# Prompts' row tiles behind the output projection: two groups of four, 12 dense products between them, and the residual sums on GpSimd

## The edit

For the prompts the eight gated tiles, their norms, `ub`, `ada2`, pooling and `w1` evictions are written out in one explicit order on VectorE and on ScalarE. VectorE drains all eight output tiles before the first `ub` bank. The residual sum of each tile goes to GpSimd, in its program behind the load of `ada` tile 10 and ahead of the loads of `ada` tile 11 and of `w1`. Tiles 4 to 7 take both norms after the `ub` evictions; TensorE has 12 products of `w1` between the two groups of transposes instead of 8. The store of the pooled samples moves ahead of the stores of tiles 4 to 7. The places of `keep` move. The samples keep their order.

```diff
-           **{("w1", max(3 * b - 27, b - 3)): (b,) for b in range(11, 31)}, ("w1", 64): (31,)}
+           **{("w1", 3 * b - 21): (b,) for b in range(11, 29)}, ("w1", 64): (29, 30, 31)}
...
-J_BEGIN = (list(range(8)), [0, 1, 2, 3, 8, 9, 10, 11])
-J_LAG = (0, 1)
-J_MOD = (7, 10)
-W1_FIRST = (8, 16)
+J_BEGIN = [0, 1, 2, 3, 8, 9, 10, 11]
+J_LAG = 1
+J_MOD = 10
+W1_FIRST = (12, 16)
...
-        t += [((hf, "w1", w), dr.w1[w], 4096) for w in ((4, 5, 0, 1, 2, 3, 6, 7) if hf == 0 else range(8))]
+        t += [((hf, "w1", w), dr.w1[w], 4096) for w in ((4, 5, 6, 0, 1, 2, 3, 7) if hf == 0 else range(8))]
...
-    first = (range(16, 24), range(16))[hf]
+    first = (range(16, 28), range(16))[hf]
...
             for tb in range(8):
+                if hf == 0 and tb == 4:
+                    e.wait_ge(*free_at("pool", 1, 15))
+                    ld(dr.pbs, pbT[1][:], pbs_out)
                 e.wait_ge(x1_made, 8 * hf + tb + 1)
                 ld(dr.x1s[1024 * hf + 128 * tb:1024 * hf + 128 * tb + 128, :], xj[hf][tb][:], x1_out[tb])
-            if hf == 0:
-                e.wait_ge(*free_at("pool", 1, 15))
-                ld(dr.pbs, pbT[1][:], pbs_out)
...
+        def add_out(hf, lo, hi):
+
+            for tb in range(lo, hi):
+                for w in range(2):
+                    e.wait_ge(*free_at("out", hf, 2 * tb + w))
+                e.wait_ge(xa1_made, 8 * hf + tb + 1)
+                e.tensor_tensor(out=xj[hf][tb][:], in0=xj[hf][tb][:], in1=tmpr[hf][tb % 2][:], op=ALU.add).then_inc(r_made, 1)
+
...
+            if i == tile_no["ada", 10]:
+                add_out(0, 0, 8)
```

ScalarE's new order:

```diff
+            def j_prompts():
+                sd("J1", 0, 0)
+                keep(("J", 0))
+                sd("J1", 0, 1)
+                sd("J1", 0, 2)
+                sd("J2", 0, 0)
+                normed_j(0)
+                sd("J2", 0, 1)
+                normed_j(1)
+                sd("J2", 0, 2)
+                sd("J1", 0, 3)
+                normed_j(2)
+                sd("J2", 0, 3)
+                normed_j(3)
+                sd("J1", 0, 4)
+                e.wait_ge(mod_made, 2)
+                modulated("J", 0, 0, h2T[0], sc2p, sh2)
+                sd("J1", 0, 5)
+                pooling(1)
+                e.wait_ge(r_made, 8)
+                w1_squared(0, 1)
+                sd("J2", 0, 4)
+                w1_squared(1, 3)
+                sd("J1", 0, 6)
+                w1_squared(3, 4)
+                sd("J2", 0, 5)
+                w1_squared(4, 5)
+                normed_j(4)
+                sd("J1", 0, 7)
+                w1_squared(5, 8)
+                sd("J2", 0, 6)
+                normed_j(5)
+                w1_squared(8, 10)
+                sd("J2", 0, 7)
+                w1_squared(10, 11)
+                normed_j(6)
+                w1_squared(11, 12)
+                normed_j(7)
```

VectorE's new order (`stats1`, `affine1`, `stats2` are the old operations under names; the sum at L1853 is gone):

```diff
+            def j_prompts():
+                gated_out(0)
+                gated_out(1)
+                stats1(0)
+                gated_out(2)
+                stats1(1)
+                scales("J1", 0, 0)
+                gated_out(3)
+                affine1(0)
+                stats1(2)
+                gated_out(4)
+                stats2(0)
+                scales("J1", 0, 1)
+                gated_out(5)
+                affine1(1)
+                scales("J2", 0, 0)
+                gated_out(6)
+                stats2(1)
+                scales("J1", 0, 2)
+                affine1(2)
+                gated_out(7)
+                scales("J2", 0, 1)
+                stats2(2)
+                stats1(3)
+                ub(1, 0, 1)
+                scales("J2", 0, 2)
+                scales("J1", 0, 3)
+                affine1(3)
+                ub(1, 1, 3)
+                stats2(3)
+                ub(1, 3, 6)
+                scales("J2", 0, 3)
+                ub(1, 6, 8)
+                ada2(6)
+                ada2(7)
+                gates(1)
+                stats1(4)
+                stats1(5)
+                scales("J1", 0, 4)
+                affine1(4)
+                pooling(1)
+                stats2(4)
+                scales("J1", 0, 5)
+                affine1(5)
+                stats1(6)
+                stats2(5)
+                scales("J2", 0, 4)
+                stats1(7)
+                scales("J1", 0, 6)
+                affine1(6)
+                stats2(6)
+                scales("J2", 0, 5)
+                scales("J1", 0, 7)
+                affine1(7)
+                stats2(7)
+                scales("J2", 0, 6)
+                scales("J2", 0, 7)
```

More of the change, by code:

```diff
@@ L819, in pool @@
         add_bias(1, xj, gb1, 0, gb1_in, 32, xa1_made, 0, 8)
[L821 to L829, removed]
+        add_out(1, 0, 2)
         load_to(tile_no[1, "w1", 0] + 1)
-        add_out(2, 4)
+        add_out(1, 2, 4)
         load_to(tile_no[1, "w1", 4] + 1)
-        add_out(4, 8)
+        add_out(1, 4, 8)
         load_to(tile_no[1, "w2", 3] + 1)
@@ L1466, in act, with normed_j, w1_squared @@
                     sd("F", 0, 4 + (2, 4, 7, 10).index(it))
-            begin, lag = J_BEGIN[hf], J_LAG[hf]
+            begin, lag = J_BEGIN, J_LAG
+            def normed_j(tb):
+                e.wait_ge(x1_out[tb], 16 * (hf + 1))
+                normed("J2", hf, tb, xj[hf][tb])
+            def w1_squared(lo, hi):
+                for it in range(lo, hi):
+                    w1(hf, it)
+                    squared(hf, it)
+            def j_prompts():
[36 more added lines that the diff above has]
+                normed_j(7)
             def j_step(s):
@@ L1474, in j_step @@
                 if s - lag - 3 in begin:
[L1475 to L1478, removed]
+                    normed_j(begin.index(s - lag - 3))
+                if s == J_MOD:
                     e.wait_ge(mod_made, 2)
                     modulated("J", hf, 0, h2T[hf], sc2p, sh2)
[L1481 to L1487, removed]
+                if J_MOD < s <= J_MOD + W1_FIRST[hf] // 4:
+                    w1_squared(4 * (s - J_MOD) - 4, 4 * (s - J_MOD))
             for p in range(16):
@@ L1503, in act @@
                     j_step(p - 9)
-            for s in range(5 * hf, begin[7] + lag + 4):
-                j_step(s)
+            if hf == 0:
+                j_prompts()
+            else:
+                for s in range(5, begin[7] + lag + 4):
+                    j_step(s)
             modulated("J", hf, 1, h2T[hf], sc2p, sh2)
@@ L1836, in dve, with gated_out @@
                     last_tiles(it)
-            begin, lag = J_BEGIN[hf], J_LAG[hf]
+            begin, lag = J_BEGIN, J_LAG
+            def gated_out(tb):
+                tr = tmpr[hf][tb % 2]
+                if tb >= 2:
+                    e.wait_ge(r_made, 8 * hf + tb - 1)
+                for w in range(2):
+                    c = slice(512 * w, 512 * w + 512)
+                    b = got("out", hf, 2 * tb + w)
+                    evicted(e.tensor_tensor(out=tr[:, c], in0=b[:], in1=gate1[hf][:, c], op=ALU.mult), "out", hf, 2 * tb + w)
@@ new lines, in stats1, with affine1, stats2 @@
+            def stats1(tb):
+                e.wait_ge(r_made, 8 * hf + tb + 1)
+                stats("J1", hf, tb, xj[hf][tb])
+            def affine1(tb):
+                if tb == 0:
+                    e.wait_ge(ln1_in, 16 * (hf + 1))
+                affine("J1", hf, tb, xj[hf][tb], ln1[hf][:, 0, :], ln1[hf][:, 1, :], 16 * hf + tb + 1, x1_made)
+            def stats2(tb):
+                e.wait_ge(x1_made, 8 * hf + tb + 1)
+                stats("J2", hf, tb, xj[hf][tb])
+            def j_prompts():
[55 more added lines that the diff above has]
+                scales("J2", 0, 7)
@@ L1839, in j_step @@
             def j_step(s):
                 if s in begin:
[L1841 to L1853, removed]
+                    gated_out(begin.index(s))
                 if s - lag in begin:
-                    tb = begin.index(s - lag)
-                    e.wait_ge(r_made, 8 * hf + tb + 1)
@@ L1857, in j_step @@
-                    stats("J1", hf, tb, xj[hf][tb])
+                    stats1(begin.index(s - lag))
                 if s - lag - 1 in begin:
@@ L1860, in j_step @@
                 if s - lag - 2 in begin:
[L1861 to L1867, removed]
+                    affine1(begin.index(s - lag - 2))
+                    stats2(begin.index(s - lag - 2))
                 if s - lag - 3 in begin:
                     scales("J2", hf, begin.index(s - lag - 3))
[L1870 to L1875, removed]
             tm = tmpf[hf]
```

## The program it belongs to

```python
merged = jax.nn.sigmoid(g_a) * ya + jax.nn.sigmoid(g_b) * yb
tm = merged @ lp['w_out'] + lp['b_out']
x = layer_norm(DEEPNORM_ALPHA * x + mod[:, 2] * tm, lp['ln1_g'], lp['ln1_b'])
h2 = layer_norm(x) * (1.0 + mod[:, 4]) + mod[:, 3]
f = jnp.square(jax.nn.relu(h2 @ lp['w_mlp1'] + lp['b_mlp1'])) @ lp['w_mlp2'] + lp['b_mlp2']
x = layer_norm(DEEPNORM_ALPHA * x + mod[:, 5] * f, lp['ln2_g'], lp['ln2_b'])
```

## Where the time went without the edit

| | |
|---|---|
| median of 3 timed runs | 1256.02 us (1253.23 to 1260.52) |
| the profiled execution's own time | 1255.63 us |
| its span on the slowest core (core 6) | 1254.5 us |
| spans of the eight cores | 1231.2 to 1254.5 us |
| PE busy | 1007.4 us (80%) |
| DVE busy | 758.8 us (60%) |
| ACT busy | 504.3 us (40%) |
| POOL busy | 293.2 us (23%) |

### Profiler output for the unedited kernel

One profiled execution on the slowest core, in us unless ns is written; L12 is line 12 of the kernel. 1 busy time (PEld: TensorE's weight loads), 2 busy tenths in 40 slices (PEclk: granted clock), 3 DMA queues, 4 the chain that ended last, 5 costly groups with the idle time before them and its releaser, 6 DMA issues.

```text
span 1254.5 us, 20786 instructions; the slowest of 8 cores (1231.2 to 1254.5 us)
## 1 busy us (share of the span) xinstructions
PE 1007.4 (80%) x6573; PEld 518.0 (41%) x6666; DVE 758.8 (60%) x1580; ACT 504.3 (40%) x725; POOL 293.2 (23%) x308
## 2 busy tenths in 40 slices
PE   0397259196799997579998959989998888999996
PEld 0354144064444443244443535434443434444443
DVE  7897589913278889967777101566337762462277
ACT  4376478534342321278883101134214475330000
POOL 2487358801002410000005000001054200033000
PEclk9999669689899999899998979989999989999998
DMA  8995757999887688567645387599955516634524
GB/s 209 193 249 158 127 107 194 186 256 260 182 162 137 101 148 197 123 163 120 133 80 159 83 162 166 115 227 192 219 130 106 130 67 166 120 68 118 101 51 84
DMA packets 90731, 186.53 MB, mean 149 GB/s; under 512 B 48320, under 2 KB 54272, under 8 KB 82176
## 3 DMA queue, kind: packets, MB, share of 16 engines
q0 software_dynamic: 15936, 78.42, 37.7%
q1 hardware_dynamic: 58400, 92.94, 26.5%
q10 hardware_dynamic: 16288, 13.83, 3.5%
HBM read 219.29 MB, written 40.08 MB: 207 GB/s over the span
## 4 chain that ended last, share of the span: by engine, by line
PE 40%; DVE 23%; DMA 11%; issue 10%; SPq 7%; ACT 3%; POOL 3%; DVEq 1%; ACTq 0%; POOLq 0%
PE psum L877 15%; PE psum L1174 12%; SPq L515 7%; PE psum L1163 4%; DVE T1S L1797 4%; DMA RS<-st 3%; DVE T1S L1794 3%; POOL W0R L767 2%; DVE RS L1801 2%; PE psum L871 2%; DMA v<-YgS 2%; DVE T2S L1795 2%; DMA yout<-xf 2%; PE psum L971 1%; PE psum L962 1%
## 5 line engine op out<-in xcount | busy, mean ns | idle before, releaser
L877 PE MATMUL psum<-h2T,wring 128*128 128x512 bf16 x1003 | 222.2, 381 | 9.4 <-ACT h2T L1212 8.4
L1174 PE MATMUL psum<-wring,hid 128*128 128x512 bf16 x749 | 167.9, 383 | 9.1 <-ACT hid L1437 4.5
L877 PEld LDWEIGHTS psum<-h2T,wring 128*128 128x128 bf16 x1024 | 100.4, 98 | 130.3 <-issue 11.7
L1936 DVE TENSOR_TENSOR rl<-psum,gate 128x512 f32<-128x512 f32 x32 | 22.1, 692 | 159.3 <-PE psum L1174 148.6
L1174 PEld LDWEIGHTS psum<-wring,hid 128*128 128x128 bf16 x768 | 75.1, 99 | 99.3 <-issue 12.2
L1450 ACT ACTIVATE rl<-psum,bias 128x512 f32<-128x512 f32 x128 | 87.2, 683 | 68.6 <-PE psum L877 63.0
L732 POOL DMA_DIRECT2D wring<-w x32 | 17.1, 535 | 375.8 <-PE psum L877 232.6
L877 PE MATMUL psum<-hTP,wring 128*128 128x512 bf16 x372 | 86.2, 384 | 3.3 <-ACT ZS L1194 2.0
L1918 DVE TENSOR_TENSOR hid<-rl 128x512 bf16<-128x512 f32 x48 | 41.8, 883 | 57.5 <-ACT rl L1450 57.5
L1797 DVE TENSOR_TENSOR T1S<-T1S,T2S 128x128 f32<-128x128 f32 x128 | 56.3, 440 | 13.4
L1496 ACT ACTIVATE sig<-psum,bias 128x512 f32<-128x512 f32 x32 | 22.0, 687 | 99.4 <-PE psum L877 87.7
(11 more groups left out here) (237 smaller groups left out, 1946.0 us busy)
## 6 DMA issues: line engine op xcount, KB each, us to landing
wring<-w POOLq DMA_DIRECT2D x32, 1024.0 KB, 10.4
wring<-w_ada POOLq DMA_DIRECT2D x12, 1024.0 KB, 16.0
xsl<-xin SPq DMA_DIRECT2D x16, 512.0 KB, 11.8
xj<-xin SPq DMA_DIRECT2D x128, 64.0 KB, 2.3
x1s<-xj SPq DMA_DIRECT2D x16, 512.0 KB, 3.8
xf<-x1s SPq DMA_DIRECT2D x16, 512.0 KB, 9.4
yout<-xf SPq DMA_DIRECT2D x124, 64.0 KB, 22.7
wy<-WYb ACTq DMA_DIRECT2D x16, 256.0 KB, 3.8
```

The costliest lines, as they stand in the source:

```text
L877: t = e.matmul(b[:], lhsT=wv[:, k, cols], rhs=rhs[:, k, ts], start=(k == 0), stop=(k == nk - 1))
L1174: t = e.matmul(b[:], lhsT=hid[:, 8 * ks + k, tb * 128:(tb + 1) * 128], rhs=wv[:, k, :], start=(ks == 0 and k == 0), stop=(ks == 3 and k == 7))
```

## Timing with the edit

New time over old: 0.9956, so close to no change.

| | before | after |
|---|---|---|
| median of 21 runs each | 1257.27 us | 1251.64 us |
| after / before | | 0.9956 (95% interval 0.9940 to 0.9972) |
| profiled execution, slowest core's span | 1254.5 us (core 6) | 1251.1 us (core 7) |

The change makes the kernel 0.4% faster, some 5.5 us (1257.27 x 0.0044). The forecast was 19 us. The ratio leaves out runs in which one die ran at a lower clock.

The account below looks back on a forecast made before the run. VectorE was taken to bound the stage behind the prompts' output projection; with w2 beginning near 652 instead of 672 us and all moving together, 1256 - 19 = 1237 us, 8 times in 10 between 1226 and 1249 us.

Parts of the forecast that it names:

- VectorE bounded the stage: Stage behind the prompts' output projection, 496 to 512 us: VectorE busy 14.22 of 16 us, TensorE only 7.82.
- Pooling with its transposes: TensorE behind ada2: first transposes at 510 us, pooling to 523 us.
- 12 products of w1: TensorE between pooling and the second transposes: 1.73 us each, ending at 544 us.
- the other 52 products: Rest of w1 on TensorE after the second transposes: 89.7 us, so w1 could end at 645 instead of 667.4 us.
- the first transposes at 510 us: TensorE, after ub ends near 503 instead of 525 us and late weight loads cost some 5 us at ada2.
- a wait for ada tile 11: TensorE at ada2: GpSimd's sums hold its next weight loads back by about 8 us, costing TensorE some 5 us.
- The second transposes at 548 us: TensorE within w1, waiting for tile 7's store: 548 instead of 563.4 us.
- GpSimd keeps pace; all tiles drained by 493 us: Eight sums of 1.23 us leave VectorE; GpSimd's of 2.35 us keep pace; tiles drained by about 493 us.
- The recurrence limits w1: Recurrence starts near 548 instead of 557.0 us, 1.39 us a step; w2 begins near 652 instead of 672 us.
- The end of the recurrence, put at 665 us: VectorE's recurrence ends near 665 us, still ahead of its first use, some 30 us into w2.
- From there all moves together: From the start of w2 on, everything shifts equally; a microsecond or two may go to transfers.
- The way to the other side: Recurrence copies, its late end and late loads stall ScalarE and TensorE through w1, clock drops: 1262 us; slower 0.05.

## Looking back

### Why the prediction was wrong

The change was forecast to shorten the kernel by 19 us, from 1256 to 1237 us. It shortened it by 0.44% (0.28% to 0.60%), some 5.5 us. The direction was right, the size was not. The main cause: the forecast gave no time to the stores of row tiles 3 and 4, and with 1 MB weight loads under way beside them these took 10 to 14 us instead of some 3, so that TensorE's first transposes came 9.7 us later than forecast and the second ones 13.6 us.

- **Held.** VectorE bounded the stage, since each pair of `ub` products waited for a bank that the next gated tile had to drain. The change runs the eight products in one piece of 13.98 us, ending 41.6 us behind the start of the output projection instead of 64.7. Pooling with its transposes took 13.1 us (13 forecast), 12 products of w1 20.88 us (20.8), and the other 52 products 89.95 us (89.7).
- **The step that failed: the first transposes at 510 us.** That is 49 us behind the start; they stand at 58.7 us, and at 70.1 us before. The forecast priced a wait for ada tile 11 (5 us; it was 6.9 us on average) and took it that tile 3 would be ready by then. But ScalarE's second norm writes over the tile that is being stored, so it waits for the store, and the store took 13.20 us on the slowest core and 10.1 to 13.6 us over the eight, as GpSimd's weight loads fill the same 16 transfer engines (90.0% of their time on the slowest core). Before, it left while the last of the earlier loads was landing, took 2.6 to 6.2 us, and ScalarE did not wait for it. This is the main cause of the small gain: with two loads issued ahead of GpSimd's last two sums and the next three held until tile 3's store had landed, the store took 2.6 to 3.0 us on all eight cores, the first transposes moved from 58.7 to 53.1 us and the start of w2 from 201.7 to 197.4 us; with three loads merely issued earlier and none held, the store still took 12.1 to 13.6 us and the transposes moved to 62.1 us; with only the last two of the five loads held, the store took 10.4 to 14.0 us and the transposes stayed at 59.0 us. What makes up the 4.1 us from 53.1 us down to the forecast wasn't tested: in the kernel with three loads held the store of tile 1 takes 10.8 to 13.9 us beside the two loads and ScalarE waits 7.5 to 10.6 us for it, ahead of tile 3's norms.
- **The second transposes at 548 us.** That is 87 us behind the start; they stand at 100.7 us, only 1.4 us earlier than before. They carry the miss of the first group (9.7 us), and 3.9 us more: 28.9 us from the first product of w1 to them, where 25 were forecast. That is the same mistake at tile 4: its store took 11.4 to 14.4 us beside the held-back loads, ScalarE waited 2.5 to 5.5 us for it, and the norms of tiles 5 to 7 follow behind. In the two kernels whose tile 4 store met fewer loads (three loads issued ahead of the last sums; the sums back on VectorE) it took 4.7 to 5.8 us, ScalarE did not wait, and the stretch was 25.0 us on cores 0 to 3, as forecast. The store of the pooled samples goes ahead of tile 4's in these two kernels as well, so its new place does not account for the 3.9 us. What holding loads behind tile 3's store won, tile 4's store gave back in part: it took 12.6 to 15.4 us there, and the stretch 30.0 us.
- **GpSimd keeps pace; all tiles drained by 493 us.** The medians were right (2.35 us a sum), but where a sum meets VectorE's operations both stretch, to 3.19 us and 3.18 us, and the last tile was drained at 500.7 us on the core that starts 2.5 us later, some 5 us behind the forecast. The loads behind the sums left 11.5 to 13.0 us later than before (the first at 39.7 against 26.7 us), not 8. The sums on GpSimd are worth little: with them back on VectorE and all else kept, w2 came 1.4 us later, and the kernel took 0.9965 of the time before (0.9931 to 1.0000).
- **The recurrence limits w1 (forecast: w2 begins only near 652 us for it).** It was to resume 9 us earlier; it resumed 0.9 us later (96.7 against 95.8 us), as VectorE reaches it only behind tile 7's second statistics. Yet w1 ran without a gap: the bound did not bind, and w2 began 9.1 us earlier instead of 20 us. The end of the recurrence, put at 665 us, was at 695.8 us on the slowest core. In part it resumed late; the rest is that eight sums of GpSimd ran beside its last steps. They did so before as well: from its resumption to its end it took 132.7 us before and 134.4 us after, where 84 steps of 1.39 us make 116.8. Holding the sums back moved the end by 16 us and the first product that reads it by about 1.4 us.
- **From there all moves together.** The first product that reads the recurrence kept 8.1 us of the 9.1 us, the first product of the samples' glu 5.4 us. The first microsecond is the recurrence's end: with GpSimd's sums held behind it, that product follows w2 in 29.6 us instead of 31.0. The other 2.7 us aren't settled: one profile of each kernel is compared, and the stretch between the two products runs from 113 to 129 us over the cores before and from 113 to 131 us after, with TensorE's longest wait for ScalarE in it, behind the store `v<-YgS`, between 2 and 14 us in both. Nothing in the stretch was changed, and its mean over the cores runs from 118.3 to 124.2 us over all eight kernels, so 2.7 us are within what it varies by.
- **The way to the other side** (a stalled w1, 1262 us) didn't come: TensorE ran w1 in one piece.

### What to carry to other kernels

When an engine is relieved, list for each product that moves forward every wait ahead of it, the transfers that were hidden among them, and price a transfer by its landing time with the neighbours it will have at its new place: the store of one tile took 2.6 to 3.0 us alone and 10 to 14 us beside weight loads. A load that isn't needed yet can wait behind a store that is, but this helps only if the load queue is then empty; taking loads off the back of a full queue changed nothing. And look at where the held loads go next: here they met the next store that TensorE depends on. A sum moved to another engine also moves whatever that engine issues behind it.

### What the runs showed of the hardware

**A short store beside a full load queue.** In the 12 us in which tile 3's store was under way in the changed kernel (core 7) the transfer engines moved 243 packets of the loads (1.74 MB, 90.0% of the time) and the 143 packets of the store (0.52 MB, 11.5%), and the 144 packets of a store by itself in 2.8 us. So a store gets turns but not an equal part of the time: a load's packet is larger (7.2 KB against 3.6 KB, 1.74/243 and 0.52/143) and holds an engine for longer (0.71 us against 0.15 us, from the shares of 16 engines' 12 us). The Trainium skill, "DMA: Bandwidth & Descriptors", section "Queues, rings and completion order", says that each transfer engine takes the queues that have work in turn, a packet at a time. By that rule the length of the other queue behind the next packet doesn't matter; the traces agree in that (over eight cores the store took a mean of 12.4 us with three loads queued and 12.2 us with five), though the packets were 1.7 to 1, not one for one.

**VectorE and GpSimd hold each other up.** GpSimd's and VectorE's timelines of the changed kernel on core 7, where a residual sum meets the first norm:

```profile
478.46 3.19 POOL L813 TENSOR_TENSOR xj<-xj,tmpr 128x1024 f32<-128x1024 f32 x1 [1.10 <-DVE tmpr L1892]
```

```profile
478.17 1.28 DVE L1628 SCALAR_TENSOR_TENSOR xj<-xj,lnsJ,ln 128x1024 f32<-128x1024 f32 x1
479.56 3.17 DVE L1630 SCALAR_TENSOR_TENSOR xj<-xj,lnsJ,ln 128x1024 f32<-128x1024 f32 x1
```

The sum takes 2.35 us alone and the norm 1.28 us. GpSimd's sum, begun during the first norm operation, ends at 481.65 us (478.46 + 3.19), and VectorE's second ends 1.08 us behind it (479.56 + 3.17 = 482.73), as if each had waited for the other to end. For small operations the factor is larger. The chain on core 7, in the recurrence, while GpSimd makes its bias sums:

```profile
668.14 0.30 DVE RS L1847
...
668.54 2.25 DVE T1S L1840
670.79 2.37 DVE T2S L1841
...
673.25 2.26 DVE T1S L1843
```

Eight operations of 0.29 us in a row, the three shown among them, take 2.25 to 2.43 us each while GpSimd makes its eight sums, about one operation to a sum. The Trainium skill, "SBUF — State Buffer", section "Who interferes with whom", says that the two engines share a port pair under an exclusive lock, and that a VectorE instruction with two SBUF inputs contends for it with a GpSimd instruction that reads SBUF; these rows agree, with 3.17 us for 1.28 and 2.25 us for 0.29.
